# One buffer moved between two rings: five raw weight buffers and four rounded ones in place of six and three

## The chip, the cores and the metric

The kernel runs on one core of a Trainium2 chip. A core has a matrix engine (TensorE, PE in the profile), a vector engine (VectorE, DVE), an engine for activation functions (ScalarE, ACT), a general one (GpSimd, POOL), and a sync engine (SyncE, SP), which here issues the weight loads. Each runs its own instructions in order; they wait for each other by semaphores. The metric is the device time of one launch, in microseconds (us).

## The reference

A decoder trunk of two layers over 256 positions of width 1024, all in float32. Each layer computes, with x <- LN(alpha x + f(x)) after each part:

```
h = silu(x @ wg) * (x @ wu);  f = 0.5 * h @ wd           # feed-forward, inner width 2816
z = x @ w_in                                             # 6400 columns
f = (sigmoid(z_gate0) * y_s5 + sigmoid(z_gate1) * y_lru  # S5, RG-LRU and RWKV-7 branches
     + sigmoid(z_gate2) * y_rw) @ mix_w_out
f = cross_attention(x, mem)                              # 4 heads of 256, 256 memory tokens
h = silu(x @ wg) * (x @ wu);  f = 0.5 * h @ wd           # feed-forward again, other weights
```

The S5 and RG-LRU branches are scans over the positions, the RWKV-7 branch is a matrix recurrence, done in four chunks of 64 positions, each with a triangular solve.

## The kernel before

**Pieces.** All large weights are used once per layer. They are cut into pieces of 1024 floats per partition (512 KB), 238 per layer, 476 in all, in the order in which PE multiplies them (PIECES). Numbered within a layer, 0 to 65 are the first feed-forward (two gate pieces, two up pieces, and two down pieces of the block before), 66 to 91 the input projection z, 92 to 99 gate columns, 100 to 107 the S5 output weights (w1, w2), 108 to 115 gates, 116 to 119 the RG-LRU output, 120 to 127 gates, 128 to 137 keys and first values of the memory, 138 to 141 the RWKV output, 142 and 143 values, 144 to 151 the mix projection, 152 to 155 values, 156 to 171 query and output of the attention, 172 to 237 the second feed-forward.

**Rounding.** A product with one pass of PE would lose bits. So a weight is taken as w = hi + lo, hi being w rounded to the type fp32r and lo the residual, also fp32r, and so is x; each product is hi*hi + hi*lo + lo*hi. For each piece ACT writes hi from the raw piece into the ring ring_hi (hi_to, line 1338), and DVE then writes lo = raw - hi in place, over the raw piece (lo_to, line 1718; ring_lo is the same memory as ring_raw). For three pieces of a layer POOL writes lo. PE needs hi at the start of a gate or up piece and lo after two thirds of it (lines 740 and 743), and both at the start of all other pieces (lines 719 to 721). Pieces 100 to 107, 116 to 119 and 138 to 141 (PLAIN) are multiplied as they are, in float32 (line 732), and have no rounding. There are 444 rounded pieces.

**Rings.** ring_raw has RAW buffers, ring_hi has SPLIT, 4 KB per partition each. SP issues the load of piece n when piece n - RAW has been multiplied (line 667, semaphore piece_multiplied). ACT rounds the piece with index i among the rounded ones when the piece with index i - SPLIT has been multiplied (line 1336) and its own load has landed.

```
if n >= RAW:
    sp.wait_ge(s_piece, n - RAW + 1)
...
if i >= SPLIT:
    act.wait_ge(s_piece, SPLITS[i - SPLIT] + 1)
loaded(act, SPLITS[i])
```

**What sets the order.** Everything is written out by hand: the place of each rounding among ACT's other instructions (hi_to with `ahead` pieces), of each residual among DVE's (lo_to), and of each piece among PE's small products. An engine that waits at such a place holds up all that stands behind it in its queue. The small parameters of a layer (38 transfers) also go through SP's queue: in layer 0, 13 each behind pieces RAW and RAW + 1 and 4 behind the following ones, in layer 1, 4 each behind pieces 0 to 9 of the layer (line 688). In layer 0 SP first issues RAW pieces, then waits for a memory clear, and goes on.

**The middle of a layer.** After piece 103 PE computes the RG-LRU gate products (line 1042), piece 104, the products G (line 1058), which wait for eight sigmoids of ACT, piece 105, more of G (1058, 1063), piece 106, 1063 again, 107, 1084, and pieces 108 and 109; then the solve begins (line 1102). ACT's queue there, in order: GLU sigmoids, the rounding of piece 108, four and four sigmoids of the RG-LRU gates, four tanh, four exp, the roundings of 109 and 110, a square root, two GLU sigmoids, the rounding of 111. DVE's: a product with the gated input, masks of G (line 2203), two operations on the squares (2212, 2213), masks (2203, 2229), merge(2) (2179, 2180, it needs the GLU sigmoid of piece 106), a mask (2234), residual 108, 2237, residual 109, merge(3), masks (2242) and 2244, on which the solve waits.

Of the kernel before, what the change touches and what calls it, by code (L numbers as in the profile page):

```python
# [44 lines left out]
ALPHA = (2 * L) ** 0.25  # L45
LN_EPS = 1e-5
GN_EPS = 64e-5
RAW = 6
SPLIT = 3
PIECE = 1024  # L50
HELD = 4
EDEC = float(np.exp(-0.5))
# [112 lines left out]
def trunk(nc, io, consts, out):  # L165
    with ExitStack() as ctx:
        cursor = [(nc.sbuf_base + 63) // 32 * 32]

        def sb(name, n, dtype=F32):

            t = nc.alloc_sbuf_tensor_at(name, [P, n], dtype, offset=cursor[0])
            cursor[0] += 4 * n
            return t, cursor[0] - 4 * n
# [10 lines left out]
        def sem(name, n=None):  # L184

            s = nc.alloc_semaphore(name)
            per_layer[s.name] = n
            return s
# [5 lines left out]

        raw, raw_at = sb("ring_raw", RAW * PIECE)
        ring_lo = nc.alloc_sbuf_tensor_at("ring_lo", [P, RAW * PIECE], F32R, offset=raw_at)
        ring_hi, _ = sb("ring_hi", SPLIT * PIECE, F32R)
        xtok_t, _ = sb("x_tok", NT * D)
# [173 lines left out]
        s_out = nc.alloc_semaphore("output_stored")  # L372
        s_w = [sem(f"weights_loaded{i}") for i in range(RAW)]
        s_piece = sem("piece_multiplied", len(PIECES))
# [168 lines left out]
        def source(l, kind, j, m):  # L543

            def rows(w, k0, nk, c0, n):
                part = w[l, bass.ds(k0 * P, nk * P), bass.ds(c0, n)]
                return part.rearrange("(k p) n -> p k n", p=P), nk, n
            if kind in PLAIN:
                w = {"w1": "s5_glu_w1", "w2": "s5_glu_w2", "lru": "lru_w_out", "rw": "rw_w_out"}[kind]
                return rows(io[w], 0, NW, 512 * j + 256 * m, 256)  # L550
            if kind in ("d0", "d1", "mix", "wo"):
                w = {"d0": "ffn1_wd", "d1": "ffn2_wd", "mix": "mix_w_out", "wo": "xa_wo"}[kind]
                return rows(io[w], j * 2 + m, 1, 0, D)
            if kind == "v":
                return rows(io["xa_wkv"], ND // 2 * m, ND // 2, D + 256 * j, 256)
            w, c0 = {"g0": ("ffn1_wg", 0), "u0": ("ffn1_wu", 0), "g1": ("ffn2_wg", 0), "u1": ("ffn2_wu", 0),
                     "z": ("w_in", 0), "gate": ("w_in", GATE0), "k": ("xa_wkv", 0),
                     "q": ("xa_wq", 0)}[kind]
            return rows(io[w], 0, ND, j * 256 + (c0 + P * m), P)

        def slot(ring, i, nk, cols):
            return ring[:, i * PIECE:i * PIECE + nk * cols].rearrange("p (k n) -> p k n", k=nk)
# [5 lines left out]
        def loaded(eng, n):  # L568

            eng.wait_ge(s_w[n % RAW], 16 * (n // RAW + 1))  # L570

        def raw_flat(n):
            return raw[:, (n % RAW) * PIECE:(n % RAW + 1) * PIECE]

        def lo_flat(n):
            return ring_lo[:, (n % RAW) * PIECE:(n % RAW + 1) * PIECE]

        def hi_flat(f):
            return ring_hi[:, (f % SPLIT) * PIECE:(f % SPLIT + 1) * PIECE]

# [115 lines left out]
        def _(pe):  # L696
# [12 lines left out]
            def take(kind, j, m):  # L709
# [4 lines left out]
                _, nk, cols = source(0, kind, j, m)  # L714
                return [slot(ring_hi, SPLIT_AT[n] % SPLIT, nk, cols), slot(ring_lo, n % RAW, nk, cols)]

# [6 lines left out]
            def half_chunk(kind, j, m, src, ready=None):  # L723
# [10 lines left out]
                elif kind in WIDE:  # L734
                    n, o = number(kind, j, m), claim(kind, j, m)
                    pe.wait_ge(s_hi, SPLIT_AT[n] + 1)
                    hi = slot(ring_hi, SPLIT_AT[n] % SPLIT, ND, P)
                    both = o[:, :].rearrange("p (a t) -> p a t", a=2)
# [584 lines left out]
        def _(act):  # L1323
# [7 lines left out]
            def hi_to(kind, j, m=1, ahead=0, l=None, further=True):  # L1331

                while hi_at[0] <= split_index(kind, j, m, ahead, l, further):
                    i = hi_at[0]
# [3 lines that stand above are left out]
# [1204 lines left out]
```

## Time and profile before

| | |
|---|---|
| time, median of 3 runs | 1641.42 us (1639.29 to 1641.63) |
| the profiled execution: its own time, its span | 1640.61 us, 1638.7 us |
| granted clock of PE, mean | 0.996 |
| PE busy | 1589.4 us, 97% |
| DVE busy | 1221.5 us, 75% |
| ACT busy | 757.0 us, 46% |
| POOL busy | 243.7 us, 15% |
| weight loads, 512 KB each | 476 |
| DMA, mean over the span | 163 GB/s |

The span is from the first to the last instruction of the profiled execution. A busy PE row counts matmuls whose ends overlap, so gaps shorter than some 0.15 us don't show. In a timeline, [1.21 <-PE bank L743] behind a row says that the engine stood idle for 1.21 us before it, and that the wait was ended by line 743 of PE.

### The profile page before, as it was taken

The page shows a single profiled execution, that of the slowest core. Times are in us where ns is not written, and L with a number is a line of the kernel's source. Part 1 is how long each engine was busy: PE and PEld are TensorE (multiplying, and loading weights), DVE is VectorE, ACT ScalarE, POOL GpSimd, SP SyncE. Part 2 cuts the span into 40 slices and gives each one's busy share as a digit, 9 for nine tenths or more (in the row PEclk, how much of TensorE's full clock was granted, in tenths as well). Part 3 has the DMA queues.
Part 4 walks back from the last instruction along what each step waited for, and adds up shares of the span by engine and source line. Part 5 has one row for each costly group of instructions (what it writes and reads, how often), then busy time and mean ns, then how long its engine had stood idle before and what let it go on. Part 6 is the DMA issues. An engine that isn't in the chain of part 4 may idle for free.

```text
span 1638.7 us, 30659 instructions
## 1 busy us (share of the span) xinstructions
PE 1589.4 (97%) x12986; PEld 1415.1 (86%) x12986; DVE 1221.5 (75%) x1591; ACT 757.0 (46%) x969; POOL 243.7 (15%) x176
## 2 busy tenths in 40 slices
PE   8999989999999999999989999999999999989997
PEld 7788889989889897888878888899898889878886
DVE  5799899868456767766688998998674658486666
ACT  3554453653253554444455455346423535454443
POOL 1123620000000212101120335100000004020101
PEclk9999999999999999999999999999999999999999
DMA  7766655433436545666676656544334455456664
GB/s 204 232 184 182 203 142 143 130 116 107 139 110 202 163 131 168 188 188 192 204 193 191 193 179 181 156 142 128 105 109 140 127 195 167 146 157 186 192 187 134
DMA packets 380912, 267.70 MB, mean 163 GB/s; under 512 B 21132, under 2 KB 361576, under 8 KB 380776
## 3 DMA queue, kind: packets, MB, share of 16 engines
q1 hardware_dynamic: 377928, 255.25, 52.6%
q10 hardware_dynamic: 2848, 10.49, 1.9%
q8 instruction: 103, 1.69, 0.4%
q14 instruction: 33, 0.27, 0.1%
HBM read 264.66 MB, written 1.05 MB: 162 GB/s over the span
## 4 chain that ended last, share of the span: by engine, by line
PE 80%; DVE 14%; issue 3%; ACT 2%; DMA 1%; SPq 0%; POOL 0%; DVEq 0%; ACTq 0%
PE bank L740 17%; PE bank L743 9%; PE bank L732 7%; PE bank L719 6%; PE banks4to L721 6%; PE banks4to L719 6%; PE banks4to L720 6%; PE bank L720 6%; PE bank L721 6%; DVE ring_lo L1718 2%; DVE small L1737 1%; DVE x_tok L1732 1%; PE bank L786 1%; PE bank L1282 1%; PE bank L1266 1%
## 5 line engine op out<-in xcount | busy, mean ns | idle before, releaser
L1718 DVE TENSOR_TENSOR ring_lo<-ring_raw,ring_hi 128x1024 fp32r<-128x1024 f32 x438 | 568.6, 1302 | 230.8 <-ACT ring_hi L1327 226.4
L1327 ACT ACTIVATE ring_hi<-ring_raw 128x1024 fp32r<-128x1024 f32 x444 | 468.2, 1058 | 472.1 <-PE bank L743 198.9
L740 PE MATMUL bank<-xT,ring_hi 128*128 128x512 f32 x1344 | 335.8, 392 | 2.7 <-ACT ring_hi L1327 2.7
L740 PEld LDWEIGHTS bank<-xT,ring_hi 128*128 128x128 f32 x1344 | 244.3, 189 | 48.4 <-issue 3.3
L719 PE MATMUL bank<-xT,ring_hi 128*128 128x256 f32 x864 | 251.7, 291 | 2.9 <-DVE ring_lo L1718 2.6
L720 PE MATMUL bank<-xT,ring_hi 128*128 128x256 f32 x864 | 244.7, 283 | 0.0
L721 PE MATMUL bank<-xT,ring_lo 128*128 128x256 f32 x864 | 244.6, 283 | 0.0
L743 PEld LDWEIGHTS bank<-xT,ring_lo 128*128 128x128 f32 x1344 | 183.5, 191 | 13.0
L743 PE MATMUL bank<-xT,ring_lo 128*128 128x256 f32 x1344 | 187.5, 283 | 0.0
L719 PEld LDWEIGHTS bank<-xT,ring_hi 128*128 128x128 f32 x864 | 165.6, 192 | 9.1 <-issue 3.9
L720 PEld LDWEIGHTS bank<-xT,ring_hi 128*128 128x128 f32 x864 | 165.7, 192 | 0.6 <-issue 0.5
L721 PEld LDWEIGHTS bank<-xT,ring_lo 128*128 128x128 f32 x864 | 165.7, 192 | 0.0
L2450 POOL TENSOR_TENSOR hT_lo<-work,hT_hi 128x512 fp32r<-128x512 f32 x44 | 70.8, 1609 | 526.4 <-ACT hT_hi L1327 526.3
L719 PE MATMUL banks4to<-ring_hi,hT_hi 128*128 128x512 f32 x352 | 138.6, 394 | 2.3 <-DVE ring_lo L1718 2.3
L721 PE MATMUL banks4to<-ring_hi,hT_lo 128*128 128x512 f32 x352 | 139.7, 397 | 0.0
L720 PE MATMUL banks4to<-ring_lo,hT_hi 128*128 128x512 f32 x352 | 139.3, 396 | 0.0
L1774 DVE TENSOR_REDUCE work<-bank 128x256 f32<-128x512 f32 x176 | 116.9, 685 | 19.7 <-PE bank L743 19.3
L732 PE MATMUL bank<-region_z,ring_raw 128*128 128x256 f32 x384 | 87.7, 383 | 0.0
L2421 POOL TENSOR_TENSOR small<-small,constants 128x1 f32<-128x1 f32 x16 | 10.9, 681 | 495.8 <-DVE small L1739 495.8
L719 PEld LDWEIGHTS banks4to<-ring_hi,hT_hi 128*128 128x128 f32 x352 | 67.4, 191 | 18.3 <-issue 3.4
L732 PEld LDWEIGHTS bank<-region_z,ring_raw 128*128 128x128 f32 x384 | 71.6, 190 | 10.0
L721 PEld LDWEIGHTS banks4to<-ring_hi,hT_lo 128*128 128x128 f32 x352 | 66.1, 188 | 14.1
(317 smaller groups left out, 2330.8 us busy)
## 6 DMA issues: line engine op xcount, KB each, us to landing
ring_raw<-in_w_in_dram SPq DMA_DIRECT2D x100, 512.0 KB, 3.9
ring_raw<-in_ffn_wg_dram SPq DMA_DIRECT2D x88, 512.0 KB, 4.3
ring_raw<-in_ffn_wu_dram SPq DMA_DIRECT2D x88, 512.0 KB, 4.1
ring_raw<-in_ffn_wd_dram SPq DMA_DIRECT2D x88, 512.0 KB, 3.6
ring_raw<-in_xa_wkv_dram SPq DMA_DIRECT2D x32, 512.0 KB, 3.8
ring_raw<-in_s_glu_w_dram SPq DMA_DIRECT2D x16, 512.0 KB, 3.5
ring_raw<-in_mix_w_out_dram SPq DMA_DIRECT2D x16, 512.0 KB, 3.4
ring_raw<-in_xa_wq_dram SPq DMA_DIRECT2D x16, 512.0 KB, 4.0
```

The costliest lines, as they stand in the source:

```text
L719: mm(o, a[0], b[0], start=first, stop=False, **kw)
L720: mm(o, a[0], b[1], start=False, stop=False, **kw)
L721: return mm(o, a[1], b[0], start=False, stop=last, **kw)
L732: last = mm(o[:, c * T:(c + 1) * T], w[:, k, c * P:(c + 1) * P], src[:, k, :], start=(k == 0), stop=(k == NW - 1))
L740: mm(both, hi[:, k, :], xT_both[:, :, k, :], start=(k == 0), stop=(k == ND - 1), skip_group_check=True)
L743: last = mm(o[:, 0:T], lo[:, k, :], src[0][:, k, :], start=False, stop=(k == ND - 1), skip_group_check=True)
L786: last = mm(os[m][1], ws[m][0][:, k, :], xT[1][:, k, :], start=False, stop=(i == ND - 1), skip_group_check=True)
L1266: last = mm(o[:, t * M:(t + 1) * M], qT[:, 2 * h + d, t * P:(t + 1) * P], kmT[:, 2 * h + d, :], start=(d == 0), stop=(d == 1))
L1327: return nc.scalar.activation(o, i, func, **kw)
L1718: st.mark(tt(lo_flat(n), raw_flat(n), hi_flat(i), ALU.subtract), s_lo["dve"])
L1774: ins = v.tensor_reduce(o[:, m * T:(m + 1) * T], x.rearrange("p (a t) -> p t a", a=2), AX.X, ALU.add)
L2450: st.mark(tt(lo, htmp[j % 2], hi, ALU.subtract), s_hl)
```

## The change

Two constants. The two rings together keep nine buffers, so all other memory stays where it is.

```diff
-RAW = 6
-SPLIT = 3
+RAW = 5
+SPLIT = 4
```

A load is issued when the piece five before it is done, not six. A rounding may start when the rounded piece four before it is done, not three. The number of load semaphores (s_w) falls from six to five. In layer 0 SP issues five pieces ahead of its first wait, and the first 13 parameter transfers stand behind piece 5, the next 13 behind piece 6.

## Rows read from the trace of the kernel before

**Rows 1.** The page, parts 1 (busy us, share, instructions) and 6 (KB, us to landing):

```profile
PE 1589.4 (97%) x12986; PEld 1415.1 (86%) x12986; DVE 1221.5 (75%) x1591; ACT 757.0 (46%) x969; POOL 243.7 (15%) x176
...
ring_raw<-in_ffn_wg_dram SPq DMA_DIRECT2D x88, 512.0 KB, 4.3
```

**Rows 2.** Timeline of ACT, second feed-forward: start us, us, what, [idle before]:

```profile
705.59 1.06 ACT L1327 ACTIVATE ring_hi<-ring_raw 128x1024 fp32r<-128x1024 f32 x1 [1.21 <-PE bank L743]
708.38 1.06 ACT L1327 ACTIVATE ring_hi<-ring_raw 128x1024 fp32r<-128x1024 f32 x1 [1.73 <-PE bank L743]
```

**Rows 3.** Timeline of SP's queue, pieces 4 and 5, and piece 6:

```profile
8.46 4.92 SPq L669 DMA_DIRECT2D ring_raw<-in_ffn_wg_dram  x2
18.07 0.37 SPq L669 DMA_DIRECT2D ring_raw<-in_ffn_wu_dram  x1
```

**Rows 4.** Timeline of ACT, the roundings of pieces 8, 9, 10 and 11:

```profile
34.23 1.06 ACT L1327 ACTIVATE ring_hi<-ring_raw 128x1024 fp32r<-128x1024 f32 x1 [5.12 <-DMA ring_raw<-in_ffn_wd_dram]
...
37.54 1.06 ACT L1327 ACTIVATE ring_hi<-ring_raw 128x1024 fp32r<-128x1024 f32 x1 [1.73 <-DMA ring_raw<-in_ffn_wd_dram]
43.65 1.06 ACT L1327 ACTIVATE ring_hi<-ring_raw 128x1024 fp32r<-128x1024 f32 x1 [5.04 <-DMA ring_raw<-in_ffn_wg_dram]
...
47.48 1.06 ACT L1327 ACTIVATE ring_hi<-ring_raw 128x1024 fp32r<-128x1024 f32 x1 [2.26 <-DMA ring_raw<-in_ffn_wg_dram]
```

**Rows 5.** Timeline of PE, the starts of pieces 10 and 11:

```profile
44.85 2.08 PE L740 MATMUL bank<-xT,ring_hi 128*128 128x512 f32 x8 [1.87 <-ACT ring_hi L1327]
...
48.68 2.07 PE L740 MATMUL bank<-xT,ring_hi 128*128 128x512 f32 x8 [0.81 <-ACT ring_hi L1327]
```

**Rows 6.** Timeline of ACT, middle of layer 0:

```profile
355.77 1.05 ACT L1327 ACTIVATE ring_hi<-ring_raw 128x1024 fp32r<-128x1024 f32 x1
...
358.73 1.57 ACT L1327 ACTIVATE work<-banks4to,param_columns 128x256 f32<-128x256 f32 x4 [0.16 <-PE banks4to L1042]
...
366.16 1.06 ACT L1327 ACTIVATE ring_hi<-ring_raw 128x1024 fp32r<-128x1024 f32 x1 [0.32 <-DMA ring_raw<-in_w_in_dram]
...
368.53 1.06 ACT L1327 ACTIVATE work<-work 128x1024 f32<-128x1024 f32 x1
369.61 1.28 ACT L1327 ACT_TABLE_LOAD   x1
375.18 0.60 ACT L1327 ACTIVATE work<-bank 128x512 f32<-128x512 f32 x1 [4.29 <-PE bank L732]
```

**Rows 7.** Timeline of PE, the first products G and the first solve step:

```profile
362.07 2.06 PE L1058 MATMUL banks4to<-work,region_a 64*128 64x128 f32 x32
...
388.69 1.16 PE L1102 MATMUL banks4to<-region_z,work 64*64 64x64 f32 x64
```

**Rows 8.** DMA issues at 355.3 us (piece 109) and at 367.8 us (piece 111):

```profile
ring_raw<-in_w_in_dram SPq DMA_DIRECT2D x1, 512.0 KB, 3.8
...
ring_raw<-in_w_in_dram SPq DMA_DIRECT2D x1, 512.0 KB, 4.0
```

**Rows 9.** Timeline of DVE, merge(2) and the last operation ahead of the solve:

```profile
375.87 0.69 DVE L2179 TENSOR_TENSOR work<-work,bank 128x512 f32<-128x512 f32 x1 [3.02 <-issue]
...
387.31 1.23 DVE L2244 TENSOR_TENSOR region_z<-region_z,constants 128x1024 f32<-128x1024 f32 x1
```

**Rows 10.** Timelines of DVE and PE, first feed-forward and second norm:

```profile
85.06 1.23 DVE L1718 TENSOR_TENSOR ring_lo<-ring_raw,ring_hi 128x1024 fp32r<-128x1024 f32 x1 [2.48 <-ACT ring_hi L1327]
...
141.50 0.47 PE L719 MATMUL banks4to<-ring_hi,hT_hi 128*128 128x512 f32 x1 [0.72 <-DVE ring_lo L1718]
...
559.38 1.09 PE L850 MATMUL banks4to<-constants,x_tok 128*128 128x128 f32 x8 [0.36 <-DVE x_tok L1751]
```

**Rows 11.** Timelines of POOL, DVE and PE, start of the input projection:

```profile
215.76 3.26 POOL L2436 TENSOR_TENSOR x_tok<-x_tok,work 128x1024 f32<-128x1024 f32 x1 [0.69 <-issue]
...
217.79 2.32 DVE L1718 TENSOR_TENSOR ring_lo<-ring_raw,ring_hi 128x1024 fp32r<-128x1024 f32 x1 [1.03 <-ACT ring_hi L1327]
...
245.93 0.36 PE L719 MATMUL bank<-xT,ring_hi 128*128 128x256 f32 x1 [0.94 <-DVE ring_lo L1718]
```

## The prediction

> **What bounds the kernel now.** I read the page's busy shares first: PE is busy for 1589.4 of 1638.7 us [rows 1]. So at most 49 us of the span can be won at all, and whatever makes PE wait once is lost for good, because PE has no idle time later to make it up. Then the timelines, stage by stage. In the feed-forward stages PE takes a piece each 2.79 us. ACT rounds at 705.59 and at 708.38, after 1.21 and 1.73 us of waiting for PE to free the buffer of three rounded pieces before [rows 2]. That wait is the one the edit aims at, yet PE has no gap there: the rounded pieces are ready before PE wants them. A fourth buffer is worth nothing in these stages. What the edit can change lies where PE, or an engine that PE waits for, stands still for a load, a rounding or a residual. I went through those places with the order of instructions in the code beside the timelines.
>
> **The rule for the loads.** With six raw buffers load n is issued when piece n-6 is done, with five when n-5 is done. So load n takes the moment of what was load n+1, and unless SP's queue differs there it lands when that one landed. In a feed-forward stage this is hidden: load n goes out when piece n-6 is done and is rounded when n-3 is done, 3 x 2.79 = 8.4 us later, and it takes 4.3 us to land (the median [rows 1]); the 4.1 us between cover one piece, 2.79. Where a rounding waits for its load, it gets later by the whole distance to the next load.
>
> **Part 1, the first 60 us.** SP issues pieces 4 and 5 from 8.46 us; piece 6 goes out at 18.07, when piece 0 is multiplied [rows 3]. Behind it stand 13 parameter transfers, then piece 7, 13 more, and so on: before piece 11 SP issues all 38 with no pause. After the edit piece 5 waits for piece 0 and takes the place at 18.07, and the condition for the 13 transfers moves with it (RAW + 2). The parameters keep their times, and each weight load from 5 on takes the place of the next.
> The roundings of pieces 8 to 11 start at 34.23, 37.54, 43.65 and 47.48, each on its load, after waits of 5.12, 1.73, 5.04 and 2.26 us [rows 4]. Shifted, pieces 7 to 10 are rounded at these times. PE starts a gate or up piece 1.2 us after its rounding starts (44.85 after 43.65, 48.68 after 47.48 [rows 4, 5]), and after a stop such a piece takes 48.68 - 0.81 - 44.85 = 3.0. Piece 7: 34.2 + 1.2 + 3.0 = 38.4. Piece 8, a down piece, needs its residual: rounding 37.54, +1.06, +1.23 for the residual (that at 85.06 [rows 10]), so start at 40.0, end 42.8. Piece 9: rounding 43.65, residual 46.0, end 49.0. Piece 10 would be ready at 48.7, PE comes at 49.0, end 51.8. Piece 11: end 54.6. Before, piece 11 started at 48.68 [rows 5] and took 3.0, so it ended at 51.7. From there on loads arrive in time in both. Cost: 54.6 - 51.7 = 2.9, with the signals between, left out above, **+3.0 us**. Bounds: 2.8, one piece, if PE then runs straight on from the same load, to 4.5, if piece 9's wait for its load at 43.65 adds half of its 5.04 us. Piece 5 itself costs nothing: it lands at about 21.9 and was rounded at 22.1 before, behind a slot wait; the fourth rounded buffer does not save the rest, as these roundings wait for loads, not for slots.
>
> **Part 2, the middle of a layer (340 to 400 us, and again in layer 1).** Here pieces 100 to 107 aren't rounded; ACT comes to the rounding of piece 108 while its load is in flight. In ACT's order stand: round 108; eight sigmoids of the RG-LRU gates; four tanh; four exp; round 109 and 110; square root; the GLU sigmoid that DVE's merge(2) waits for. Before, 108 was rounded at 355.77, the second four sigmoids ran from 358.73, and PE, which waits for all eight, was ready at 362.07 [rows 6, 7]: 1.8 us of slack after 360.30.
> After: load 108 goes out when 109 did, at 355.3, and that transfer took 3.8 us [rows 8]. Rounding 359.2 to 360.3, sigmoids 3.14 us (two of 1.57 [rows 6]) to 363.5, so PE stops for 363.5 - 362.07 = 1.45 us. Load 110 goes out when piece 105 is done instead of 104. That was at 367.8, when load 111 went out and took 4.0 us [rows 8]; now it is 369.25, and load 110 lands at 373.15 instead of 366.1. ACT's rounding of 110, before at 366.16 right after a wait for this load, runs 373.2 to 374.3. Behind it in ACT's queue are a table load of 1.28, the root of 1.06, another table load of 1.28 (368.53 and 369.61 [rows 6]), so the GLU sigmoid starts at 378.1; it started at 375.18, when PE had finished piece 106 (376.6 now, so ACT is late, not PE). merge(2) on DVE moves from 375.87 to 378.7, +2.8 [rows 9]. From merge(2) DVE runs without a pause through masks, residuals 108 and 109, merge(3) and the two operations that end at 388.54 (the last starts at 387.31 and takes 1.23 [rows 9]). PE's first solve step waits for it and starts at 388.69 [rows 7]: 0.15 us of slack. So DVE's 2.8 replaces PE's 1.45: **+2.8 us per layer, +5.6**. Bounds per layer: 1.45 (DVE catches up) to 3.4. No recovery follows: DVE and PE hand the solve back and forth.
>
> **Part 3, small places.** Pieces 142 and 143 were rounded behind their loads too, and get later by some 3 us; DVE's merges before the mix projection lie behind. My chain puts residual 145 at 532.8, PE wants it at 532.9. The second layer's start has the same 38 parameter transfers, but with five pieces ready when PE starts. Both have little or nothing left over: 0 to 3.0 (the price of part 1); I take **+0.4** together, as each place still covers its shift.
>
> **Part 4, what the fourth rounded buffer gives.** (a) At 85.06 DVE has waited 2.48 us for a rounding [rows 10]: ACT had stood at a slot wait and then did parameter work (lines of prep2 and prep3). A slot earlier ACT comes sooner. DVE is busy from there to PE's stop of 0.72 us at 141.50 [rows 10], but its sums need PE's products in between, which cap any lead. Bounds per layer 0 and -0.72; as DVE is otherwise unbroken I take three quarters, -0.55: **-1.1**. (b) In the second norm a residual in the chain that waited for a slot-bound rounding starts sooner, and PE's stop of 0.36 at 559.38 hangs on that chain [rows 10] (0 to -0.36 per layer, I take all of it): **-0.7**. (c) At 245.93 PE has waited 0.94 us for a residual [rows 11]; DVE is busy without a break from 217.79, where it had waited 1.03 us for a rounding held by a slot. But the residual at 217.79 took 2.32 us where 1.23 is usual, and it ended 1.1 us after POOL's operation of 3.26 us from 215.76 [rows 11]. Started at 216.76 it would still meet that operation, and end at 220.1 as before. I take 0, the other end is -0.94 per layer.
> The Trainium skill, page "SBUF — State Buffer", section "SBUF: two separate sides", says that VectorE and GpSimd share a port pair under an exclusive lock, so that a VectorE operation with two inputs in SBUF fully blocks until GpSimd's ends. The row agrees (219.02 + 1.1). By that rule the earlier rounding is worth nothing here and the sum stays at +7.2; if the 2.32 us were the operation's own, it would be +5.3.
>
> **Sum.** +3.0 + 5.6 + 0.4 - 1.1 - 0.7 = +7.2 us. The profiled execution took 1640.61 us, 1.9 more than its span, and is 0.8 under the median of the runs, 1641.42; I add to the median: **1648.6 us**.
>
> **Rivals.** (A) *Only the first half of part 2*: DVE absorbs what ACT adds after 368 us. For it: DVE waited 3.02 us before merge(2). Against: that wait ended on the very sigmoid that moves. 3.0 + 2.9 + 0.4 - 1.8 = +4.5: 1645.9, chance 0.12. (B) *The start alone*: rounding 108 finds its load (lands by 357.3, so the sigmoids' slack of 1.8 covers it). Against: the two loads of this stage shown took 3.8 and 4.0 us [rows 8]. +3.0 - 1.8 = +1.2: 1642.6, chance 0.08. (C) *Not slower: DVE's lead*. DVE is ahead by a piece wherever ACT waited for a slot, and the stops of 0.72, 0.36 and 0.94 us all go, 4.0 in two layers, with part 2 hidden: 3.0 - 4.0 = -1.0, 1640.4. It decides only from the point where load 108 costs less than its 1.8 us of slack. Chance 0.07, 0.03 of it for more than 3.3 us. (D) *Later loads hurt more*: the places of part 3 cost their 3 us each, per layer: above +10, 1652 and more, chance 0.11. (E) The forecast, within +5 to +10, 1646.4 to 1651.4: 0.62.
> A difference of 0.2%, 3.3 us, is about what a measurement of this kernel can tell from none. Slower: E, A and D, 0.85; same 0.12; faster 0.03. The range leaves out B, C and the far part of D: 1643.5 to 1652.0.
>
> **What would show it.** After: piece 6's load at about 24.1 us; roundings at about 34.2, 37.5, 43.6, 47.5 still on loads, with PE some 3 us behind by 60 us; in the middle of the layer ACT waiting for loads at about 3 and 9 us after where it did, PE with a new stop of 1.4 us before line 1058 and one before line 1102; feed-forward pieces at the same 2.79 us, with ACT's waits for slots shorter. PE's stops at 141 smaller, at 245 the same. I am wrong if ACT's queue holds no wait at piece 108, or if PE's new stops are made up by DVE.

## The result and the profile after

| | before | after |
|---|---|---|
| time, median of 5 runs (range) | 1641.42 us (1639.29 to 1641.68) | 1647.56 us (1645.52 to 1649.03) |
| the profiled execution: own time, span | 1640.61, 1638.7 | 1649.03, 1647.2 |
| granted clock of PE, mean | 0.996 | 0.993 |

The changed kernel takes 1.0039 times as long, 95% interval 1.0028 to 1.005: 6.1 us more in the medians. The forecast was +7.2. The profiled execution of the changed kernel was the slowest of its five runs, so its trace shows more than the medians do.

The page after, parts 1, 5 and 6, the lines that answer to [rows 1] and the two groups of roundings and residuals:

```profile
PE 1593.3 (97%) x12986; PEld 1418.0 (86%) x12986; DVE 1231.6 (75%) x1591; ACT 749.7 (46%) x969; POOL 244.0 (15%) x176
...
L1718 DVE TENSOR_TENSOR ring_lo<-ring_raw,ring_hi 128x1024 fp32r<-128x1024 f32 x438 | 577.0, 1326 | 142.0 <-ACT ring_hi L1327 137.1
L1327 ACT ACTIVATE ring_hi<-ring_raw 128x1024 fp32r<-128x1024 f32 x444 | 463.4, 1055 | 294.4 <-DMA ring_raw<-in_ffn_wu_dram 87.1
...
ring_raw<-in_ffn_wg_dram SPq DMA_DIRECT2D x88, 512.0 KB, 3.9
```

The page before, part 5, the same group of roundings:

```profile
L1327 ACT ACTIVATE ring_hi<-ring_raw 128x1024 fp32r<-128x1024 f32 x444 | 468.2, 1058 | 472.1 <-PE bank L743 198.9
```

ACT's idle time before roundings fell from 472.1 to 294.4 us, and its largest share is now a load, not PE. That is the edit doing what it says, and in the stage with most of these waits it is worth nothing: in the second feed-forward ACT waits 2.01 us for a load where it waited for PE to free a buffer [rows 2], and PE still has no gap there.

Timeline of ACT after, second feed-forward (the second of these roundings waits for nothing):

```profile
705.95 1.06 ACT L1327 ACTIVATE ring_hi<-ring_raw 128x1024 fp32r<-128x1024 f32 x1 [2.01 <-DMA ring_raw<-in_ffn_wd_dram]
708.46 1.05 ACT L1327 ACTIVATE ring_hi<-ring_raw 128x1024 fp32r<-128x1024 f32 x1
```

**Where the 8.5 us between the two spans lie.** For every piece I took the time at which PE signals it done, from the start of the span, after minus before. I call this difference the shift. It changes by more than 0.1 only at these places (us, rounded, small steps left out; it is +0.21 at the first piece and +8.51 at the last):

| place | pieces | shift | forecast |
|---|---|---|---|
| start | 3 to 11 | +3.56 | +3.0 |
| first feed-forward, both layers | 44 and 64; 282 and 302 | -0.66, -0.69 | -1.1 |
| input projection, stop of 0.94 | 68 | 0 | 0 |
| middle, layer 0 and layer 1 | 103 to 112; 342 to 351 | +2.44, +3.23 | +5.6 |
| first values of the memory | 135, 136; the same in layer 1 | -0.45, -0.43 | none |
| mix projection, its second piece | 145; 383 | 0, +0.30 | with the next |
| start of layer 1 | 246, 247 | +0.86 | +0.4 |
| second norm | 154; 392 | -0.60, -0.59 | -0.7 |
| norms with another clock | 172, 238, 410 | -0.27, +0.67, +0.68 | none |

**Start.** Timeline of ACT after, the roundings of pieces 7, 8, 9 and 10:

```profile
33.77 1.06 ACT L1327 ACTIVATE ring_hi<-ring_raw 128x1024 fp32r<-128x1024 f32 x1 [4.49 <-DMA ring_raw<-in_ffn_wu_dram]
37.15 1.06 ACT L1327 ACTIVATE ring_hi<-ring_raw 128x1024 fp32r<-128x1024 f32 x1 [2.32 <-DMA ring_raw<-in_ffn_wd_dram]
...
42.92 1.06 ACT L1327 ACTIVATE ring_hi<-ring_raw 128x1024 fp32r<-128x1024 f32 x1 [4.20 <-PE banks4to L721]
46.92 1.06 ACT L1327 ACTIVATE ring_hi<-ring_raw 128x1024 fp32r<-128x1024 f32 x1 [2.94 <-DMA ring_raw<-in_ffn_wg_dram]
```

Against [rows 4] the places are the same within 0.8 us and the piece in each is one earlier, as forecast. (PE L721 is named before 42.92 because PE's last step and the load of piece 9 ended together.) PE now stops 1.87 us before piece 7 and 2.43 us before piece 9, and twice in this stretch its granted clock falls to half, 1.2 GHz. Timeline of PE after, the first product of piece 9:

```profile
45.29 0.50 PE L719 MATMUL banks4to<-ring_hi,hT_hi 128*128 128x512 f32 x1 [2.43 <-DVE ring_lo L1718]
```

Windows of 5 us after, busy time of each engine, then the granted clock (third number from the end):

```profile
35.00:40.00 5.00, 5.00 (x19) 4.10 (x20) 4.04 (x5) 1.58 (x2) 0.00 (x0) 0.66 1.00 187
40.00:45.00 5.00, 2.85 (x12) 1.98 (x11) 1.05 (x2) 1.06 (x1) 0.00 (x0) 1.00 1.10 279
45.00:50.00 5.00, 4.71 (x14) 3.72 (x15) 3.48 (x7) 2.64 (x3) 1.43 (x1) 0.66 1.21 290
```

**Middle of layer 0.** Timelines of ACT, PE and DVE after, beside [rows 6, 7, 9]. The kernel is 3.2 us late when it comes here (the shift at piece 102):

```profile
362.46 1.06 ACT L1327 ACTIVATE ring_hi<-ring_raw 128x1024 fp32r<-128x1024 f32 x1 [3.40 <-DMA ring_raw<-in_w_in_dram]
...
376.08 1.06 ACT L1327 ACTIVATE ring_hi<-ring_raw 128x1024 fp32r<-128x1024 f32 x1 [4.10 <-DMA ring_raw<-in_w_in_dram]
...
380.81 0.60 ACT L1327 ACTIVATE work<-bank 128x512 f32<-128x512 f32 x1
```

```profile
366.48 2.06 PE L1058 MATMUL banks4to<-work,region_a 64*128 64x128 f32 x32 [1.15 <-ACT work L1327]
...
374.92 1.16 PE L1063 MATMUL banks4to<-work,region_a 64*64 64x64 f32 x64 [0.75 <-DVE region_r L2203]
...
394.31 1.16 PE L1102 MATMUL banks4to<-region_z,work 64*64 64x64 f32 x64 [0.82 <-DVE region_z L2244]
```

```profile
381.50 0.69 DVE L2179 TENSOR_TENSOR work<-work,bank 128x512 f32<-128x512 f32 x1 [4.06 <-issue]
...
392.94 1.23 DVE L2244 TENSOR_TENSOR region_z<-region_z,constants 128x1024 f32<-128x1024 f32 x1
```

Less 3.2, the rounding of 108 starts at 359.3 (forecast 359.2), PE goes on at 363.3 (363.5), the rounding of 110 starts at 372.9 (373.2), merge(2) at 378.3 (378.7), and the solve 2.4 us late (2.8).

### The profile page after: what moved, and what is told of

The parts are those of the page before. It is cut to its first block, busy times and chain, and to the rows that moved or that the text cites. A ratio compares the mean times of both kernels' runs of the same rounds, so it can differ in the third digit from the quotient of the medians.

```text
span 1647.2 us, 30658 instructions
## 1 busy us (share of the span) xinstructions
PE 1593.3 (97%) x12986; PEld 1418.0 (86%) x12986; DVE 1231.6 (75%) x1591; ACT 749.7 (46%) x969; POOL 244.0 (15%) x176
## 4 chain that ended last, share of the span: by engine, by line
PE 77%; DVE 14%; issue 3%; ACT 2%; DMA 2%; SPq 1%; POOL 0%; DVEq 0%; ACTq 0%
PE bank L740 17%; PE bank L743 9%; PE bank L719 6%; PE banks4to L719 6%; PE banks4to L721 6%; PE banks4to L720 6%; PE bank L720 6%; PE bank L721 6%; PE bank L732 6%; DVE ring_lo L1718 3%; DVE small L1737 1%; DVE x_tok L1732 1%; DMA ring_raw<-in_w_in_dram 1%; ACT work L1327 1%; PE bank L1282 1%
## 5 line engine op out<-in xcount | busy, mean ns | idle before, releaser
L1718 DVE TENSOR_TENSOR ring_lo<-ring_raw,ring_hi 128x1024 fp32r<-128x1024 f32 x438 | 577.0, 1326 | 142.0 <-ACT ring_hi L1327 137.1
L1327 ACT ACTIVATE ring_hi<-ring_raw 128x1024 fp32r<-128x1024 f32 x444 | 463.4, 1055 | 294.4 <-DMA ring_raw<-in_ffn_wu_dram 87.1
L721 PE MATMUL bank<-xT,ring_lo 128*128 128x256 f32 x864 | 244.4, 283 | 0.0
L721 PEld LDWEIGHTS bank<-xT,ring_lo 128*128 128x128 f32 x864 | 165.5, 192 | 0.0
L721 PE MATMUL banks4to<-ring_hi,hT_lo 128*128 128x512 f32 x352 | 140.3, 399 | 0.0
L721 PEld LDWEIGHTS banks4to<-ring_hi,hT_lo 128*128 128x128 f32 x352 | 66.4, 189 | 14.2
```

The lines of the kernel that those rows point to most:

```text
L721: return mm(o, a[1], b[0], start=False, stop=last, **kw)
L1327: return nc.scalar.activation(o, i, func, **kw)
L1718: st.mark(tt(lo_flat(n), raw_flat(n), hi_flat(i), ALU.subtract), s_lo["dve"])
```

## The experiments

Ratios are to the kernel before, in the same comparison, with 95% intervals; in that measure the changed kernel is 1.0039, about 1647.1 us in a comparison where the kernel before takes 1640.7.

**1. The raw half alone**, RAW = 5, SPLIT = 3.

> Five raw buffers with three rounded ones: the raw half of the change alone. Forecast's steps: the losses of the start and of the middle stay (+3.0 + 5.6 + 0.4 = +9.0 over the kernel before), the gains of the fourth rounded buffer go; with the gains that the trace of the changed kernel shows (0.41 + 0.24 + 0.59 us a layer, 2.5 in all) it should take 1650.0 us, 2.5 more than the changed kernel's 1647.6. Rival: the fourth rounded buffer is worth nothing and the small gains in the trace are something else; then 1647.6. Second rival: the fourth buffer is itself a loss (ACT rounds earlier and delays other work); then below 1646.

Measured: 1649.46 us, 1.0053 (1.004 to 1.0065), +8.8. In its trace the gains of the first feed-forward, the first values and the second norm are gone (PE's stops are back at 0.73 and 0.35 us), the losses stay, as expected. Going from six raw buffers to five costs 8.8 us, and the fourth rounded buffer gives some 2.4 back (1649.5 - 1647.1; 3.4 in the traces). The intervals of the two kernels overlap, so the 2.4 rest on the traces' stops as much as on the times.

**2 to 5. The middle.** Two edits on ACT. The first puts the rounding of piece 108 behind the loop over the eight sigmoids, the second leaves that of 110 to the call behind the GLU sigmoid:

```diff
-                hi_to("gate", 4, 0, further=False)
                 for g in range(2):
...
+                hi_to("gate", 4, 0, further=False)
                 act.wait_ge(*at(s_lga, 4))
```

```diff
-                hi_to("gate", 4)
+                hi_to("gate", 4, further=False)
                 act.wait_ge(*at(s_lq, 1))
                 st.mark(f(th_, th_, ACT.Sqrt), s_lm)
                 glu_sigmoid(1)
                 hi_to("gate", 5, 0)
```

Both, on the changed kernel:

> The changed kernel with two roundings moved on ACT: that of piece 108 behind the eight sigmoids, that of piece 110 behind the square root and the GLU sigmoid of merge(2). No other engine's order changes. If the middle of a layer costs what the trace shows (2.5 us in layer 0, 2.7 in layer 1) through these two waits, the time falls by 5.2 to 1642.4 and the stops of PE at lines 1058 (1.15 us) and 1102 (0.82 us) go. Rival A (only the sigmoids matter, DVE absorbs the rest): the time falls by 2.4 to 1645.2. Rival: the residuals of 108 and 110 are now what is late, as their loads land no earlier, and DVE holds the solve: no change, 1647.6.

The first alone:

> The changed kernel with the rounding of piece 108 alone moved behind the eight sigmoids. The forecast says that DVE's lateness (merge(2) waits for ACT, which waits for load 110) replaces PE's stop and doesn't add to it: PE's stop of 1.15 us before line 1058 goes, but the solve starts as late as before and the stop before line 1102 grows from 0.82 to about 2 us; no change, 1647.6. Rival, the two stops add: 1.15 us less in each layer, 1645.2.

The second alone:

> The changed kernel with the rounding of piece 110 alone moved behind the square root and the GLU sigmoid of merge(2); that of 108 stays before the sigmoids. The forecast's 2.8 us of DVE came from ACT's wait for load 110. With the sigmoids alone moved 2.3 us were won in all (1.15 a layer) and with both 4.3, so this one alone should leave PE's stop of 1.15 before line 1058 and take away the 0.82 before line 1102 and the 0.18 at line 1063: about 2 us in two layers, 1645.0. Rival: the late sigmoids alone carry through to the solve, by PE's 1.15 us, and DVE's part comes back in another place: no change, 1647.

Both, on the kernel before:

> The kernel before (six and three) with the same two roundings moved on ACT: that of piece 108 behind the eight sigmoids, that of 110 behind the GLU sigmoid of merge(2). A control: if these two orders only matter because a load is late with five buffers, they give nothing here, within 1 us of the kernel before (1640.7). Rival: the moved order is better by itself (ACT's sigmoids come 1.06 us earlier in any case) and its gain has nothing to do with the buffers: 3 us or more faster, as 4.3 were won on the changed kernel.

| kernel | time | ratio | shift of the middle in the trace, layer 0, layer 1 |
|---|---|---|---|
| changed | 1647.56 | 1.0039 (1.0028 to 1.005) | +2.44, +3.23 |
| both moved | 1642.72 | 1.0013 (1.0004 to 1.0022) | +0.01, 0.00 |
| 108 alone | 1644.77 | 1.0024 (1.0015 to 1.0033) | +1.36, +2.02 |
| 110 alone | 1645.62 | 1.0028 (1.0018 to 1.0039) | +1.40, +1.33 |
| before, both moved | 1640.34 | 1.0 (0.999 to 1.0009) | 0.00, 0.00 |

Timelines of PE, first solve step with 108 alone moved:

```profile
393.23 1.16 PE L1102 MATMUL banks4to<-region_z,work 64*64 64x64 f32 x64 [0.82 <-DVE region_z L2244]
```

and with 110 alone moved, the first products G and the solve:

```profile
365.53 2.06 PE L1058 MATMUL banks4to<-work,region_a 64*128 64x128 f32 x32 [1.15 <-ACT work L1327]
...
392.32 1.16 PE L1102 MATMUL banks4to<-region_z,work 64*64 64x64 f32 x64
```

These two waits are the whole of the middle: with both gone it costs nothing in the trace, and on six and three, where the loads are in time, the same order gives nothing. The times agree: 1.0039 falls to 1.0013, some 4.3 us, which the intervals know to about 2 us either way, so that the 5.67 of the traces lies inside. My expectation of no change for 108 alone was wrong: the median was 2.3 us lower. The two intervals overlap, but the trace agrees, with a middle shorter by 2.28 us, and the stop before line 1102 stayed at 0.82. In the traces the two parts, 2.28 and 2.93, make 5.2 of the 5.67. I had read my own sum badly: merge(2) is late by PE's stop as well, since load 110 goes out when PE is done with piece 105. Take the stop away and that load goes out as much earlier.

**6 to 9. The start.** Only the number of parameter transfers behind each piece in layer 0 is changed. On the changed kernel, one piece later (0, 13, 13, 4, 4, 4); in all three edits the line that deletes the issued parameters changes with it:

```diff
-                        for dst, src, s in params[:13 if n < RAW + 2 else 4]:
+                        k = 0 if n < 6 else 13 if n < 6 + 2 else 4
+                        for dst, src, s in params[:k]:
...
```

> The changed kernel with the 38 parameter transfers of layer 0 issued one piece later on SP's queue: none behind piece 5, 13 each behind pieces 6 and 7, so that piece 6 is loaded ahead of them as in the kernel before. If part 1 is a matter of the weight loads standing behind these transfers, pieces 6 to 10 land about one place sooner and the start loses 3 to 3.9 us less: 1644.0. Rival: the start is slow because load 5 and all after it wait for a multiplied piece, whatever stands between them: no change, 1647.6. Second rival: the parameters come later and ACT and DVE, which prepare them, are held instead: up to 1 us slower than the changed kernel.

Evenly, on the changed kernel and on the kernel before:

```diff
-                        for dst, src, s in params[:13 if n < RAW + 2 else 4]:
+                        for dst, src, s in params[:6]:
...
```

> The changed kernel with the 38 parameter transfers of layer 0 spread evenly: 6 behind each piece from 5 on, in place of 13, 13, 4, 4, 4. The theory is that the start is slow because SP takes 0.3 to 0.6 us to issue each transfer, 13 in a row hold the next weight load back by some 5 us, and pieces 7 to 9 are late by that; spread, each load is held by some 2 us and all should land in time. Then PE's stops between 30 and 50 us (4.3 us in the changed kernel, 3.6 before) go, and with them what the clock fell behind them: about 1.7 + 3.6 + 1 = 5 to 6 us less, 1641.5. Rival: the transfers themselves fill the DMA engines (their busy share is 1.0 to 1.2 there), so it doesn't matter in which order they are issued: no change, 1647. Second rival: the loads come in time but parameters come later and PE or POOL wait for these: within 2 us of 1647.

> The kernel before with the same even spread, 6 transfers behind each piece from 6 on. The same theory: PE's stops of 0.69, 0.20, 1.87 and 0.81 us before 50 us go, 3.6 less: 1637.1. Rival as for the changed kernel: no change, 1640.7.

By SP's issue time, on the kernel before:

```diff
+SPREAD = dict(enumerate((7, 6, 6, 6, 3, 3, 3, 3, 1)))
...
-                        for dst, src, s in params[:13 if n < RAW + 2 else 4]:
+                        k = SPREAD.get(n - RAW, 0)
+                        for dst, src, s in params[:k]:
...
```

> The kernel before with the same spread by issue time (7, 6, 6, 6, 3, 3, 3, 3, 1 from piece 6 on). With 6 each only one stop of 0.44 us was left before 60 us, so at most 0.4 is to be won: 1636.5. Rival: the parameters end later (SP is done with them two pieces later) and POOL or PE, which wait for all of them, stop: 1638 or more.

| kernel | time | ratio | shift, pieces 3 to 11 | pieces 3 to 20 |
|---|---|---|---|---|
| changed | 1647.56 | 1.0039 (1.0028 to 1.005) | +3.56 | +3.56 |
| one piece later | 1644.80 | 1.0025 (1.0016 to 1.0034) | +0.25 | +0.25 |
| 6 each | 1643.80 | 1.002 (1.0011 to 1.0029) | -2.88 | -1.63 |
| before, 6 each | 1636.81 | 0.9977 (0.9968 to 0.9986) | -3.87 | -3.87 |
| before, by issue time | 1636.90 | 0.9974 (0.9965 to 0.9984) | -4.37 | -4.37 |

Runs 6 and 8 met their numbers (1644.0 and 1637.1) within 0.8 us; run 9, spread by issue time, was to win 0.4 us more than run 8 and can't be told from it. The loads were late because of what stands between them in SP's queue. The same transfers in another order took all or most of the stops away. In the kernel before, loads 6 to 9 landed 3.9 to 4.7 us after their issue, while their issues lay 3.3 to 6.0 us apart with the parameters between them: up to there it is the issue that is late, not the transfer. Timeline of SP's queue, the kernel before with 6 each: pieces 11 and 12, and two of the large transfers between them.

```profile
33.82 0.67 SPq L669 DMA_DIRECT2D ring_raw<-in_ffn_wg_dram  x1
...
35.31 2.56 SPq L682 DMA_DIRECT2D region_z<-in_s_b_im_dram  x2
...
39.73 0.59 SPq L669 DMA_DIRECT2D ring_raw<-in_ffn_wu_dram  x1
```

A small transfer holds the queue 0.3 us, a large one 0.6 and more (two of them 2.56), so six large ones still held a weight load by 5 us. With six raw buffers this is covered, and no stop of PE for a rounding or a residual is left between 20 and 60 us. With five it isn't. Timeline of PE, the changed kernel with 6 each:

```profile
46.10 2.08 PE L740 MATMUL bank<-xT,ring_hi 128*128 128x512 f32 x8 [1.26 <-ACT ring_hi L1327]
...
49.57 2.08 PE L740 MATMUL bank<-xT,ring_hi 128*128 128x512 f32 x8 [0.44 <-ACT ring_hi L1327]
```

The expected 1641.5 was missed by 2.3 us for that reason: the start of this trace is 2.2 us behind that of six and three with the same spread, by piece 20. The Trainium skill, page "DMA: Bandwidth & Descriptors", section "Issuing engines are not separate DMA queues", says that issuing from several engines saves only the time on the issuing sequencer. Here the SP rows show that this time is what was missing; moving the parameters to another engine's queue was not tried.

**10 and 11. Both losses removed**: both roundings moved, with 6 transfers each, then spread by issue time.

> The changed kernel with the even spread of the parameters and the two moved roundings of the middle: both losses taken away, the gains of the fourth rounded buffer kept (1.3 us at the end of the trace of the kernel with the middle alone moved). If all three add up: 1640.7 - 3.6 - 1.3 = 1635.8, the fastest, 1.3 below the kernel before with the even spread. Rival: with the parameters even, some other place hangs on the fifth buffer's loss: 1637 or more, no faster than six and three with the same spread.

> The changed kernel with both roundings of the middle moved, and layer 0's parameters spread by what SP takes to issue them: 7, 6, 6, 6 of the small ones (0.3 us each), then 3, 3, 3, 3, 1 of the large ones (0.6 us each), so that no piece's load is held by more than 2.4 us. With 6 each the large ones still held piece 11 by 6 us and PE stopped for 1.9 and 0.3 us. If that is all that was left, the time is 1637.9 - 2.0 = 1635.9, under six and three with 6 each (1636.8). Rival: even so a load is late in the start and five buffers stay behind six: 1637 or more.

Measured: 1637.89 us, 0.9983 (0.9974 to 0.9992), and 1636.46 us, 0.9972 (0.9963 to 0.9982). The first fell to its rival (PE stopped 1.89 us at piece 11); the second met its number within 0.6. It can't be told from six and three with the same spread (0.9974): the losses repaired, five and four is as good as six and three, not better. The traces show where the gains of the fourth rounded buffer (3.4 us) went: five and four wins 4.39 us at its start as six and three does (4.37), but gives 0.81 back by piece 20, loses 1.8 at the start of layer 1, whose parameters were not spread, and 0.3 at the mix projection.

**12. The step taken twice**, RAW = 4, SPLIT = 5.

> The step taken twice: four raw buffers and five rounded ones. By the forecast's rule a load takes the moment of the load after it once more, and costs only where a rounding stands at its load: start and middle lose at least as much again as the first step's raw half (8.8 us), the places of part 3 (pieces 142, 143, start of layer 1) lose their cover too, the fifth rounded buffer gives nothing more: 1656 to 1668. In the feed-forward a load has 3 x 2.79 = 8.4 us from its issue to PE's turn and needs about 4.1 to land and 2.4 to be split: 1.9 us remain, no loss. Rival: the feed-forward stages become bound by the loads too; with 0.5 us for each of 350 pieces that would be 1800 or more. Second rival: the loss saturates, as SP was never more than one piece late: 1649.

Measured: 1723.12 us, 1.0502 (1.0488 to 1.0516), +82. Far more than the 1656 to 1668 expected, and not where the rival put it: from piece 12 to piece 65, the first feed-forward, the shift grows by 3.0 us. The middle costs 19.6 us in layer 0 and 20.3 in layer 1, of 89 at the last piece of the trace. The next largest costs are the start (7.1), the start of layer 1 with the norm before it (6.4) and the attention (5.2 in each layer); I didn't follow these.

Timelines of SP's queue, ACT and PE, middle of layer 0:

```profile
378.32 29.59 SPq L669 DMA_DIRECT2D ring_raw<-in_w_in_dram  x4
```

```profile
382.16 1.06 ACT L1327 ACTIVATE ring_hi<-ring_raw 128x1024 fp32r<-128x1024 f32 x1 [10.14 <-DMA ring_raw<-in_w_in_dram]
```

```profile
386.19 3.79 PE L1058 MATMUL banks4to<-work,region_a 64*128 64x128 f32 x32 [7.89 <-ACT work L1327]
...
415.08 3.68 PE L1084 MATMUL banks4to<-region_a,work 64*64 64x64 f32 x64 [7.57 <-DVE work L2234]
```

Load 108 now waits for piece 104 itself, at 378.3. PE's next work needs the sigmoids, which stand on ACT behind the rounding of 108. So load, rounding, sigmoids and PE run one after the other: 382.16 - 378.32 = 3.8 for the load, 1.0, 3.0, and PE has stood 7.89 us. No distance between two loads is left to count; the load's whole time is paid. The clock pays too: behind the two stops lines 1058, 732 and 1084 take 3.79, 4.59 and 3.68 us, where at full clock they take 2.06, 3.72 and 2.08, 4.2 us in all. With the stops, 7.89 + 7.57, that is the 19.6. The rule "one place later" holds only until the piece waited for is the one just ahead of the stop.

## Why the prediction was right, point by point

**What bounds it; feed-forward.** Right: ACT's idle time before roundings shrank by 178 us and PE took notice only at the few places of the table.

**Part 1, the start, +3.0.** Right in place and in its cause; its size came out between two kinds of execution, which was luck. Where the clock stayed full, the trace lost 2.11 us (raw half alone) and 1.71 (both roundings moved). Where it fell, the trace lost 3.56 (changed kernel), 3.74 (108 alone moved) and 2.79 (110 alone moved), with the same order of loads and roundings in this stretch. The changed kernel lost more than the raw half alone for two reasons: piece 9 was rounded 1.0 us later still (42.92 against 41.95), and the clock took 1.5 during piece 9; 0.9 of this came back, as the stop before piece 10 is gone. The forecast had no term for the clock. The term that it had too large is the rounding of piece 9 at 43.65. I let it keep the landing of load 10 before. Issued at the same moment, 37.4 us, it landed after 4.5 us with the raw half alone, where load 10 had taken 6.1, and was rounded at 41.95. DMA issues of the kernel before (piece 10) and of the raw half alone (piece 9):

```profile
ring_raw<-in_ffn_wg_dram SPq DMA_DIRECT2D x1, 512.0 KB, 6.1
```

```profile
ring_raw<-in_ffn_wd_dram SPq DMA_DIRECT2D x1, 512.0 KB, 4.5
```

In the changed kernel the same load took 5.6 us, and 5.1 and 5.8 with the roundings moved, so its source alone doesn't set its time. What does wasn't found. That the parameters' issue is the cause, which Part 1 took from the order in the code, is shown by runs 6 to 9.

**Part 2, the middle, +5.6.** Right: 5.67 in the traces, 4.3 in the times of the kernel with both moved, whose stops were taken away. The chain held at each row to 0.5 us. The slack of 1.8 us before line 1058 and of 0.15 before line 1102 was there as read. "DVE's 2.8 replaces PE's 1.45" is true of the total only; each wait has its own price, as runs 3 and 4 show.

**Part 3, small places, +0.4.** Its size was low: +0.86 at the start of layer 1, where PE stops before down pieces, and +0.30 at the mix in layer 1. I had counted on the five pieces that are ready when PE starts; they don't quite cover it. Timeline of PE after:

```profile
855.42 0.47 PE L719 MATMUL banks4to<-ring_hi,hT_hi 128*128 128x512 f32 x1 [0.26 <-DVE ring_lo L1718]
...
858.72 0.50 PE L719 MATMUL banks4to<-ring_hi,hT_hi 128*128 128x512 f32 x1 [0.28 <-DVE ring_lo L1718]
```

**Part 4, gains.** (a) The stop of 0.72 is 0.31 and a second, smaller gain came at piece 64: -1.35 for -1.1. (b) -1.19 for -0.7: the stop of 0.36 is gone, and the 0.23 more came with it; why wasn't looked into. The gain at the first values (-0.9 in the two layers together) I had not seen. It is the fourth rounded buffer's, as it is missing with the raw half alone. (c) Right: the stop of 0.94 stands. Timelines of DVE, POOL and PE after:

```profile
218.72 4.56 DVE L1718 TENSOR_TENSOR ring_lo<-ring_raw,ring_hi 128x1024 fp32r<-128x1024 f32 x2
```

```profile
218.93 3.27 POOL L2436 TENSOR_TENSOR x_tok<-x_tok,work 128x1024 f32<-128x1024 f32 x1 [0.68 <-issue]
```

```profile
249.11 0.36 PE L719 MATMUL bank<-xT,ring_hi 128*128 128x256 f32 x1 [0.94 <-DVE ring_lo L1718]
```

The rounding does come sooner: two residuals now stand together, yet they take 4.56 us beside POOL's operation up to 222.20. Timeline of DVE before, two residuals later in the same stage:

```profile
224.76 2.36 DVE L1718 TENSOR_TENSOR ring_lo<-ring_raw,ring_hi 128x1024 fp32r<-128x1024 f32 x2
```

By the rule of the Trainium skill cited in the prediction ("SBUF — State Buffer", "SBUF: two separate sides") DVE is held until POOL ends; the trace agrees (222.20 + 1.1 = 223.3, the end of the pair). The raw half alone has no sooner rounding, and its stop is the same, 0.95.

**The sum.** +7.2 against 6.1 in the medians. The gains were larger by 1.6 and the start at full clock smaller by about 1; against this, part 3 was larger by 0.8 and the lower clock in part made up for the start. So the sum is nearer than its terms are, by luck in these three. The trace's 8.5 is no better measure of the change: 1.1 of it are the norms, where the clock also falls in the kernel before, and some of the start is the clock's. Rivals B and C fell with the stop before line 1058, A with the one before line 1102, and D with the small places, 1.2 us in all.

## What to carry to other kernels

A ring's depth is worth nothing in the stage with the most waits if nobody behind the waiter is late; look for the places where a consumer in fixed order stands at its load with other engines' work queued behind it. There, move the wait behind that work: two roundings moved on ACT took back some 4.3 of the 6.1 us. And look at what the issuing queue spends between two large loads: 38 small transfers in runs of 13 cost this kernel 4 us before any ring was touched, and spreading them gave the best time of the study with either ring.

## What the runs showed of the hardware

**The clock fell behind new stops, in some executions only.** In the changed kernel PE stood 1.87 us and then ran at the half level, 1.2 GHz (0.66 is the mean of the window from 35 to 40 us); in the kernel with the raw half alone it stood 2.03 us at the same place, with the same products before, and stayed at 2.4 GHz. Timelines of PE, changed kernel, then raw half alone, piece 7:

```profile
34.97 3.17 PE L740 MATMUL bank<-xT,ring_hi 128*128 128x512 f32 x8 [1.87 <-ACT ring_hi L1327]
37.94 1.62 PE L743 MATMUL bank<-xT,ring_lo 128*128 128x256 f32 x8
```

```profile
35.02 2.08 PE L740 MATMUL bank<-xT,ring_hi 128*128 128x512 f32 x8 [2.03 <-ACT ring_hi L1327]
36.94 1.11 PE L743 MATMUL bank<-xT,ring_lo 128*128 128x256 f32 x8
```

Up to line 838 this is 4.43 against 2.87 us, 1.56 for one stretch. It cost nothing in the end: with the raw half alone PE stands 1.44 us before piece 8, and it starts that piece at 39.8 in both. Behind the stop of 2.43, the first to the last matmul of piece 9 took 4.21 us for 2.67, and the raw half alone's next stop, 0.69, is not there. So these stops cost their length and, in some executions, up to 1.5 us behind it, less what the next wait hid. The clock also falls at the norms, in the kernel before too (granted 0.77 from 625 to 640 us, 0.89 in the changed kernel), and not in every execution: from 820 to 835 us it is 0.89 in the changed kernel and 1.00 with the raw half alone. By piece 238 the shift has grown by 0.67 us there; in the kernel before the clock is 1.00 in that window. What decides whether it falls isn't shown.

**SP's issue of a transfer isn't small.** It takes mostly 0.3 us for a parameter row of some KB and 0.6 for one of 64 to 256 KB, at times over 1.2: some 18 us of SP's time for all 38, in a stage in which a weight load is due every 2.79.
